# Stick-breaking attention with one sigmoid, suffix products carried over units of 512 keys, and the values taken as steps

### What does this kernel compute?

```python
def stick_breaking_attn(q, k, v):
    scale = dh ** -0.5
    for i in range(t // SB_BLOCK):
        n_keys = (i + 1) * SB_BLOCK
        q_blk = q[:, :, i * SB_BLOCK:n_keys]
        k_blk = k[:, :, :n_keys]
        v_blk = v[:, :, :n_keys]
        z = jnp.einsum('bhtd,bhsd->bhts', q_blk, k_blk).astype(jnp.float32) * scale
        strict = s_pos < t_pos
        log_beta = jax.nn.log_sigmoid(z)
        log_1m_beta = jnp.where(strict, jax.nn.log_sigmoid(-z), 0.0)
        between = lax.cumsum(log_1m_beta, axis=3, reverse=True) - log_1m_beta
        weights = jnp.where(strict, jnp.exp(log_beta + between), 0.0)
        outs.append(jnp.einsum('bhts,bhsv->bhtv', weights.astype(v.dtype), v_blk))
...
    o_c = merge_heads(o_c) * jax.nn.silu(gc)
    y = jnp.concatenate([o_a, o_b, o_c], axis=-1) @ w_out[l]
    x = x + gate[:, None, :] * y
```

### What was edited?

- The sum of weights times values is written by parts. With S the suffix product of the rests, a weight is S one key further on less S at the key itself, so the output is the sum over keys of S times (previous value - value), plus the last value of the tile. S alone is needed: one sigmoid, no multiplication into the shares, and S is what is transposed and multiplied. The mask is in the scan itself: its second operand is 1 where the key is not strictly before the query and 0 elsewhere, under a maximum.
- The steps of the values are made in the projection stage, by matmuls with a bidiagonal matrix and a carry matrix (8 matmuls of 256 to 512 columns), and the last value of each tile by 16 matmuls of one column. GpSimd builds those matrices there; it no longer pads keys.
- The work goes by pairs of heads and units of at most 512 keys: 24 units (16 pairs of tile and head pair; those with over 512 keys have two units, later keys first). A scan of a second unit starts from the first unit's last element. One activation takes both heads of a unit.
- The scores of the two heads of a pair are multiplied with 64 rows each, in the two row halves of the array; the values of two heads go to the two column halves, in turn. The residual gate's row is made in four groups of 32 output rows, copied by ScalarE and summed by one more matmul.
- The transposed products of both heads are copied by ScalarE alone. The weights of the output projection are loaded ahead of those for the residual gate's row; the splits start at other points.

```diff
--- before.py
+++ after.py
@@ -1232,32 +1232,42 @@
                 V.tensor_scalar(k.oT[first_block + nob + fb][:, 512:1024], bank(out_banks[1][2 * fb + 1]), gain, None, ALU.mult).then_inc(t_st_dve, 1)
...
 def stage_stick_projection(nc, k):
     p = k.place
-    k.sb_v = p("sb_v", [P, NT, 256], 128)
+    raw = p("sb_v_raw", [P, NT, 256], 176)
+    k.sb_dv = p("sb_v_steps", [P, NT, 256], 128)
     k.sb_gT = [p(f"sb_gT_{g}", [P, T], kb) for g, kb in enumerate((116, 124))]
-    k.sb_k = p("sb_keys_padded", [P, 4, T], 192)
-    padded = Steps(k, "sb_keys_padded")
-    jobs = token_jobs(k.c_vgc, 0, 256, lambda i: k.sb_v[:, i, :])
+    k.sb_seen = p("sb_not_strict", [P, T], 216)
+    k.sb_group_rows = p("sb_group_rows", [P, P], 221)
+    k.sb_last = k.small[:, 0:16]
+    step, carry_in = p("step_matrix", [P, P], 220), p("carry_in_matrix", [P, P], 220.5)
+    built = Steps(k, "stick_constants")
+    jobs = token_jobs(k.c_vgc, 0, 256, lambda i: raw[:, i, :])
     for g in range(2):
         jobs += feature_jobs(k.c_vgc, 256 + g * P, k.sb_gT[g], "silu", "act")
     split = {k.c_vgc: SplitWeights(nc, k, k.c_vgc, (136,))}
     proj = Projection(nc, k, "stick_proj", jobs, split=split)
+    stepped, step_st, last_mm, last_st = (k.sem(f"stick_{n}") for n in ("steps", "steps_stored", "last_rows", "last_rows_stored"))
     with nc.Block() as block:
         @block.gpsimd
         def _(pool):
-            for g in range(2):
-                pad_keys(pool, k.sb_k[:, 2 * g:2 * g + 2, :], lambda rows: k.sb_kT[g][rows, :], padded)
+            mark = lambda ins: pool.wait_ge(built.sem, built.mark(ins))
+            mark(pool.memset(step[:, :], 0.0))
+            mark(pool.affine_select(out=step[:, :], in_=step[:, :], compare_op=ALU.not_equal, fill=-1.0, base=0,
+                                    pattern=[[-1, P]], channel_multiplier=1))
+            mark(pool.affine_select(out=step[:, :], in_=step[:, :], compare_op=ALU.not_equal, fill=1.0, base=1,
+                                    pattern=[[-1, P]], channel_multiplier=1))
+            mark(pool.memset(carry_in[:, :], 0.0))
+            mark(pool.affine_select(out=carry_in[:, :], in_=carry_in[:, :], compare_op=ALU.not_equal, fill=1.0, base=-(P - 1),
+                                    pattern=[[-1, P]], channel_multiplier=1))
+            mark(pool.memset(k.sb_seen[:, 0:T - P], 0.0))
+            mark(pool.memset(k.sb_seen[:, T - P:T], 1.0))
+            mark(pool.affine_select(out=k.sb_seen[:, T - P:T], in_=k.sb_seen[:, T - P:T], compare_op=ALU.is_ge, fill=0.0, base=0,
+                                    pattern=[[1, P]], channel_multiplier=-1))
+            mark(pool.memset(k.sb_group_rows[:, :], 0.0))
+            for row in range(0, P, 32):
+                mark(pool.memset(k.sb_group_rows[row:row + 1, :], 1.0))
         @block.scalar
         def _(act):
@@ -1266,65 +1276,95 @@
         @block.tensor
         def _(pe):
+            def steps(n):
+                tiles = slice(2 * n, 2 * n + 2)
+                bank = k.banks[:, 4 + n, :]
+                nc.tensor.matmul(bank, step[:, :], raw[:, tiles, :], start=True, stop=False)
+                if n:
+                    ins = nc.tensor.matmul(bank, carry_in[:, :], raw[:, 2 * n - 1:2 * n + 1, :], start=False, stop=True)
+                else:
+                    ins = nc.tensor.matmul(bank[:, 256:512], carry_in[:, :], raw[:, 0, :], start=False, stop=True)
+                ins.then_inc(stepped, 1)
             proj.pe_split_jobs(pe, 0, 4)
-            for j in range(4, len(jobs)):
+            for j in range(4, 10):
                 proj.pe_split_jobs(pe, j, j + 1)
+            pe.wait_ge(built.sem, 13)
+            pe.wait_ge(proj.stored["act"], 4)
+            pe.wait_ge(proj.stored["dve"], 4)
+            for n in range(4):
+                steps(n)
+            for j in range(10, len(jobs)):
+                proj.pe_split_jobs(pe, j, j + 1)
+            pe.wait_ge(proj.stored["act"], 5)
+            for g in range(2):
+                for i in range(NT):
+                    c = NT * g + i
+                    ins = nc.tensor.matmul(k.banks[:, 0, c:c + 1], raw[:, i, g * P:(g + 1) * P], k.ident[:, P - 1:P], start=True, stop=True)
+            ins.then_inc(last_mm, 1)
         @block.vector
         def _(dve):
             split[k.c_vgc].split_dve(dve)
             run_stores(nc, proj, dve, "dve")
+            for n in range(4):
+                dve.wait_ge(stepped, n + 1)
+                nc.vector.tensor_copy(k.sb_dv[:, 2 * n:2 * n + 2, :], k.banks[:, 4 + n, :].rearrange("p (i f) -> p i f", i=2)).then_inc(step_st, 1)
+            dve.wait_ge(last_mm, 1)
+            nc.vector.tensor_copy(k.sb_last, k.banks[:, 0, 0:16]).then_inc(last_st, 1)
 def stage_stick_attention(nc, k):
     p = k.place
...
+    A = [p(f"sb_rest_{n}", [P, 2, 512], kb) for n, kb in enumerate((136, 140, 144))]
+    RT = [p(f"sb_restT_{n}", [P, 2, 4, P], kb) for n, kb in enumerate((88, 92, 148))]
+    items = [(i, g) for i in range(NT) for g in range(2)]
+    units = [(m, c) for m, (i, g) in enumerate(items) for c in ((1, 0) if i >= 4 else (0,))]
+    N = len(units)
+    last = [n for n, (m, c) in enumerate(units) if c == 0]
     s = lambda n: k.sem("sb_" + n)
...
+    z_mm, rest, scanned, t_mm, rt_st, pv, o_done = s("z"), s("rest"), s("scanned"), s("turned"), s("restT"), s("out"), s("out_stored")
+    k.split_out = [SplitWeights(nc, k, k.c_out[h], (176 + 16 * h,)) for h in range(2)]
     k.split_kv = SplitWeights(nc, k, k.c_kv, (40,))
     k.o_hi, k.o_lo = ([p(f"mixed_{part}_{c}", [P, KB, P], kb + 4 * c, F32R) for c in range(2)] for part, kb in (("hi", 112), ("lo", 120)))
     o_rounded, o_split = s("mixed_rounded"), s("mixed_split")
...
+    ada_gate = [p(f"ada_gate_weights_{q}", [P, KB, 512], kb) for q, kb in enumerate((56, 40))]
+    grouped = p("gate_row_groups", [P, 512], 164)
+    gate_in, bias_in, gate_mm = [s(f"ada_gate_in_{i}") for i in range(2)], s("gate_bias_in"), s("gate_groups")
+    grouped_st, gate_sum, gate_done = s("gate_groups_stored"), s("gate_row_summed"), s("gate_row_done")
+    SPLITS = ((k.split_out[0], 6, 2), (k.split_out[1], 10, 1), (k.split_kv, 20, 2))
+    GROUPS, SUMS = {13: 0, 17: 1}, {15: 0, 19: 1}
     gate_cols = lambda q: slice(q * W512, (q + 1) * W512)
+    gate_bank = k.banks[:, 7, :]
     sc = DK ** -0.5
-    def width(n):
-        return (items[n][0] + 1) * P
+    def blocks(n):
+        m, c = units[n]
+        i = items[m][0]
+        return i - 3 if c else min(i + 1, 4)
     def z(n):
-        return k.banks[:, 2 * (n % 2):2 * (n % 2) + 2, :].rearrange("p b c -> p (b c)")[:, 0:width(n)]
+        return k.banks[:, 2 * (n % 2):2 * (n % 2) + 2, 0:blocks(n) * P]
+    def out(m):
+        return k.banks[:, 6, 0:P]
     with nc.Block() as block:
         @block.sync
         def _(sp):
+            k.w.load_up_to(sp, k.c_out[1])
             sp.dma_start(k.gate_row[:, :], k.b_ada[0, 2 * D:3 * D].partition_broadcast(P)).then_inc(bias_in, 16)
...
+            for q in range(2):
+                sp.dma_start(ada_gate[q][:, :, :], k.w_ada[0][:, 2 * D + q * 512:2 * D + (q + 1) * 512].rearrange("(k p) n -> p k n", p=P)
+                             ).then_inc(gate_in[q], 16)
+            sp.wait_ge(gate_mm, 1)
             k.w.load_up_to(sp, k.c_kv)
         @block.gpsimd
         def _(pool):
-            pool.wait_ge(o_done, 4)
+            pool.wait_ge(o_done, 2)
             for n, (b, src) in enumerate(mixed_pieces(k, 0)):
                 nc.gpsimd.tensor_copy(k.o_hi[0][:, b, :], src).then_inc(o_rounded, 1)
                 pool.wait_ge(o_rounded, n + 1)
@@ -1335,135 +1375,137 @@
         @block.scalar
         def _(act):
             def sigmoids(n):
-                w = width(n)
                 act.wait_ge(z_mm, n + 1)
                 if n >= 2:
...
+                    act.wait_ge(scanned, 2 * (n - 1))
+                if n >= 3:
+                    act.wait_ge(t_mm, n - 2)
+                nc.scalar.activation(A[n % 3][:, :, 0:blocks(n) * P], z(n), ACT.Sigmoid, scale=-sc).then_inc(rest, 1)
+            def turned_rest(n):
+                act.wait_ge(t_mm, n + 1)
+                if n >= 3:
+                    act.wait_ge(pv, n - 2)
+                nc.scalar.activation(RT[n % 3][:, :, 0:blocks(n), :], k.banks[:, 4:6, 0:blocks(n) * P].rearrange("p h (j t) -> p h j t", t=P),
+                                     ACT.Copy).then_inc(rt_st, 1)
             sigmoids(0)
+            sigmoids(1)
             for n in range(N):
...
+                if n + 2 < N:
+                    sigmoids(n + 2)
+                turned_rest(n)
                 for split, first, each in SPLITS:
                     if first <= n < first + KB // each:
+                        if split is k.split_kv and n == first:
+                            act.wait_ge(gate_mm, 2)
                         split.split_act(act, blocks=range(each * (n - first), each * (n - first) + each))
+                if n in GROUPS:
```

(125 more changed lines are left out.)

16 lines of the change are left out of this document (removed).

### Where does the old version spend its time?

One profiled execution on the slowest core, in us unless ns is written; L12 is line 12 of the kernel. 1 busy time (PEld: TensorE's weight loads), 2 busy tenths in 40 slices (PEclk: granted clock), 3 DMA queues, 4 the chain that ended last, 5 costly groups with the idle time before them and its releaser, 6 DMA issues. The chain is left out here.

```text
span 1316.2 us, 16611 instructions; the slowest of 8 cores (1289.0 to 1316.2 us)
## 1 busy us (share of the span) xinstructions
PE 1111.5 (84%) x6450; PEld 897.3 (68%) x6450; DVE 628.2 (48%) x1238; ACT 460.6 (35%) x971; POOL 143.5 (11%) x181
## 2 busy tenths in 40 slices
PE   0479999979999989897788999878996799555997
PEld 0438789968999879555567888853575558555963
DVE  0670257363028542459965755463779542103320
ACT  0860243464123552235622323123666241102310
POOL 2000030000011002103742121200000000000100
PEclk9989999989998998899998999867888898877999
DMA  8800200022200020442021104520011110994982
GB/s 261 252 1 0 64 1 1 1 65 65 64 1 1 1 65 1 110 167 55 1 68 48 34 18 117 147 90 0 1 64 65 66 62 2 286 223 68 284 262 94
DMA packets 93878, 104.63 MB, mean 79 GB/s; under 512 B 34252, under 2 KB 60300, under 8 KB 93800
## 3 DMA queue, kind: packets, MB, share of 16 engines
q1 hardware_dynamic: 62120, 102.00, 25.3%
q10 hardware_dynamic: 31616, 1.56, 1.6%
q0 software_dynamic: 64, 0.02, 0.0%
HBM read 102.92 MB, written 0.64 MB: 79 GB/s over the span
## 5 line engine op out<-in xcount | busy, mean ns | idle before, releaser
L451 PE MATMUL banks<-chunk_hi,h_hi_at 128*128 128x256 f32 (+1 forms) x384 | 118.9, 310 | 3.6 <-DVE chunk_lo L549 2.6
L452 PE MATMUL banks<-chunk_lo,h_hi_at 128*128 128x256 f32 (+1 forms) x384 | 117.1, 305 | 0.0
L453 PE MATMUL banks<-chunk_hi,h_lo 128*128 128x256 f32 (+1 forms) x384 | 117.1, 305 | 0.0
L2621 PE MATMUL banks<-ffn_inT,weights_at 128*128 128x130 f32 x704 | 84.2, 284 | 36.0 <-DVE ffn_conv L2634 28.4
L2621 PEld LDWEIGHTS banks<-ffn_inT,weights_at 128*128 128x128 f32 x704 | 83.8, 200 | 36.3 <-issue 36.3
L451 PE MATMUL banks<-h_hi_at,chunk_hi 128*128 128x512 f32 x224 | 90.2, 403 | 5.2 <-DVE chunk_lo L549 3.1
L452 PE MATMUL banks<-h_lo,chunk_hi 128*128 128x512 f32 x224 | 88.3, 394 | 0.0
L453 PE MATMUL banks<-h_hi_at,chunk_lo 128*128 128x512 f32 x224 | 88.2, 394 | 0.0
L451 PEld LDWEIGHTS banks<-chunk_hi,h_hi_at 128*128 128x128 f32 x384 | 75.3, 196 | 8.4 <-DVE chunk_lo L549 3.0
L452 PEld LDWEIGHTS banks<-chunk_lo,h_hi_at 128*128 128x128 f32 x384 | 75.3, 196 | 2.5
L453 PEld LDWEIGHTS banks<-chunk_hi,h_lo 128*128 128x128 f32 x384 | 75.1, 196 | 2.6
(11 more groups left out here) (459 smaller groups left out, 2396.3 us busy)
## 6 DMA issues: line engine op xcount, KB each, us to landing
weights_at<-in_w_in SPq DMA_DIRECT2D x13, 2048.0 KB, 10.8
weights_at<-in_w_up SPq DMA_DIRECT2D x22, 1024.0 KB, 11.8
ada_weights<-in_w_ada SPq DMA_DIRECT2D x4, 2048.0 KB, 27.6
weights_at<-in_w_out SPq DMA_DIRECT2D x4, 2048.0 KB, 20.8
weights_at<-in_w_down SPq DMA_DIRECT2D x4, 2048.0 KB, 10.5
x_tiles<-in_x SPq DMA_DIRECT2D x2, 2048.0 KB, 14.0
ada_gate_weights<-in_w_ada SPq DMA_DIRECT2D x2, 2048.0 KB, 17.0
x_ring<-in_x SPq DMA_DIRECT2D x8, 512.0 KB, 4.1
```

The source lines that it names most:

```text
L451: nc.tensor.matmul(out, a_hi, b_hi, start=start, stop=False)
L452: nc.tensor.matmul(out, a_hi, b_lo, start=False, stop=False)
L453: return nc.tensor.matmul(out, a_lo, b_hi, start=False, stop=stop)
L2621: ins = nc.tensor.matmul(bank(n), w[:, b, c0:c0 + P], k.hnT[:, b, :], start=(b == 0), stop=(b == KB - 1))
```

### How fast was the old version?

| | |
|---|---|
| median of 3 runs | 1320.08 us (1315.2 to 1323.35) |
| the profiled execution | 1317.9 us, slowest core's span 1316.2 us (core 3) |
| spans of the cores | 1289.0 to 1316.2 us, mean granted clock 0.908 to 0.930 |
| PE busy over the span | 1111.5 us (84%) |
| VectorE, ScalarE, GpSimd busy | 628.2 us (48%), 460.6 us (35%), 143.5 us (11%) |
| attention stage on core 3 | 542.8 us (first scores) to 680.4 us (first product of the next stage) |
| projection stage ahead of it | VectorE busy 1.95 us, PE busy 42.57 us of the 44 us from 500 to 544 us |

### What was predicted before the run?

VectorE bounds the attention stage before, TensorE after: 84 us of work, 95 with start and stalls, saving 43 us; the TensorE-bound projection stage gains 12. Net about 31 us less: 1289 us, between 1271 and 1308.

### Faster or slower?

New time over old: 0.9547, so faster.

The changed kernel took 1261.56 us (median of four runs), the kernel before 1318.57 us in the same comparison: ratio 0.9547, 95% interval 0.9447 to 0.9646. One of its four runs was slow (1361.08 us, with one die at a granted clock of about 0.80), and the ratio goes by the three fast ones, 1253.15 to 1266.72 us. By the medians it is 57 us faster. 31 us had been forecast, and the time lies 9 us under the range.

A forecast was written before the change was run, and what follows sets the result against it.

The forecast's parts named there:

- VectorE bounds all but the first items: Attention stage before the change, 137.6 us long: VectorE busy 19.45 of 20 us, TensorE 15.91, TensorE waiting 24.1 us.
- the sum of TensorE's work, 84 us: Attention stage: transposes 22, value products 36, scores 18 and gate 8 us, with halves overlapping for scores and gate only.
- the 95 us for the stage: Attention stage after the change: TensorE's 84 us plus a slow start and small stalls, saving 43 us.
- 288 instructions at 0.124 us: Attention stage, value products on TensorE: 36 us, without overlap since their short weight loads go one after another.
- Transposes: Attention stage, TensorE: 144 transposes at 0.156 us, 22 us.
- The scores overlapped as forecast: Attention stage, TensorE: scores take 36 us without overlap of the array's halves, 18 us with it.
- The gate's row: Attention stage, residual gate's row on TensorE: 16 us without overlap of the array's halves, 8 us with it.
- about 55 us for VectorE: Attention stage, VectorE's remaining work: scans at 43.2 us, a little for 16 more starts, and 16 stores.
- allowance of 11 us for start and stalls: Attention stage: eight small units waiting on sigmoid, scan, transpose and copy, plus small stalls, taking 84 us to 95.
- The projection stage: Bound by TensorE; eight step matmuls at 0.99 us, sixteen short ones and a wait for stores add 12 us.
- The way to end slower: Halves don't overlap, TensorE has 110 us, units wait, clock falls: stage 135 us, projection 14 more, kernel 1331; slower 0.04.
- the forecast had 94 for them: Attention stage, TensorE without overlap of the array's halves: scores 36 us, transposes 22, value products 36.

### Why was the prediction wrong in its size?

**The main cause: VectorE's queue set the pace in the larger part of the stage, and it was emptied.** The forecast had VectorE as the bound and the work taken off it as the gain. This held for the later items: in the kernel before, VectorE was busy 19.45 of 20 us there. The change takes the multiplication of the suffix product into the shares (39.3 us), two maskings per tile and head (10.9 and 9.5 us) and the copies out of PSUM (7.9 us) off it. With products of the widths of that multiplication and of the maskings put back beside the scans, and nothing else altered, the attention stage took 119.0 us, against 81.6 in the changed kernel and 138.3 before: 37.4 of the 56.7 us gained are VectorE's work. With the wide product alone put back it took 99.6 us.

**A second cause, not in the forecast's account.** The forecast said that VectorE bounds all but the first items. In the kernel before it does so only from about 600 us on, with the stage's start at 542.8; in the 40 us ahead of that it was busy 12.50 and 13.51 of 20 us, and TensorE 18.78 and 17.44 (third and first number behind the lengths):

```profile
560.00:580.00 20.00, 18.78 (x72) 9.71 (x70) 12.50 (x27) 6.96 (x16) 0.85 (x2) 0.96 0.75 259
580.00:600.00 20.00, 17.44 (x75) 9.94 (x74) 13.51 (x22) 8.84 (x16) 2.74 (x2) 1.00 0.39 98
```

The two groups of the residual gate's row stand there, each 7.03 us of TensorE at a stretch, and VectorE ran dry behind each:

```profile
570.51 7.03 PE L1391 MATMUL banks<-ada_gate_weights,small 128*128 128x512 f32 x16
578.78 0.28 DVE L1450 TENSOR_TENSOR mixed_outT<-banks,sb_gT 64x128 f32<-64x128 f32 x1 [4.79 <-PE banks L1383]
581.85 7.03 PE L1391 MATMUL banks<-ada_gate_weights,small 128*128 128x512 f32 x16
590.45 0.28 DVE L1450 TENSOR_TENSOR mixed_outT<-banks,sb_gT 64x128 f32<-64x128 f32 x1 [4.70 <-PE banks L1383]
```

The kernel with VectorE's work put back keeps the change's gate row, which takes TensorE 3.8 us and 2.3 for its sums. Of the 19.3 us that it is still faster than the kernel before, 14.7 are gained by the end of the first four query tiles (46.6 against 61.3 us from the start of the stage, core 0), and none in the first two (24.2 against 23.2): they lie in the third and fourth, where the gate's row stood before. So the trace places most of the rest at the gate's row; no run tried the row alone. The share of the halves in scores and values is not a term to be added: undoing them cost 8.3 us in the changed kernel, but where VectorE sets the pace they may well be worth less.

**The step that failed: the sum of TensorE's work, 84 us, and the 95 us for the stage made from it.** The stage took 81.6 us. Two things made the terms too large, and one term was missing.

- *The column halves do overlap for the values.* The forecast held that the value products' short weight loads would go one after another, and put 288 instructions at 0.124 us, 36 us in all. In turn between the halves one took 0.064 us, 18.4 us in all, which is 18 of the 22 us by which the sum was too large. The weight loads were busy 15.4 us, against 22.2 head by head: the loads overlap as well. The Trainium skill, page "TensorEngine Tiling (Array Packing)", section "Key Properties", says that "Different tiles can execute LdWeights and Matmul in parallel"; the trace agrees, by those 15.4 and 22.2 us.
- *Pace from a merged row.* The 0.124 us is the length of a row of the timeline by its count: 14 value instructions in 1.74 us. But the slower start of the first instruction and the tail of the last record are in a row once, however many instructions it has. Three rows of the kernel before, the first two of one head each, the third of two heads:

```profile
568.75 0.87 PE L1383 MATMUL banks<-sb_weightT,sb_v 128*64 128x128 f32 x6
...
659.65 1.74 PE L1383 MATMUL banks<-sb_weightT,sb_v 128*64 128x128 f32 x14
...
676.49 3.33 PE L1383 MATMUL banks<-sb_weightT,sb_v 128*64 128x128 f32 x32
```

  Eight more instructions took 0.87 us more, 0.109 each. At that pace 288 take 31 us, so some 5 of the 18 us are this error and some 13 the overlap. The third row would be 3.70 us long at 0.109; it is 3.33, as its two heads go to two halves and overlap where they meet. Head by head in the changed kernel the pace was 0.095 for the same reason. Transposes came at 0.128 us and not 0.156, 18.4 us and not 22. The scores overlapped as forecast: 36 x 0.53 = 19 us against 18. The gate's row took 3.8 us for its 32 matmuls, where 8 were forecast: four groups overlap, not two.
- By the changed kernel's own paces the sum is 19 (scores) + 18.4 (144 transposes at 0.128) + 18.4 (288 value instructions at 0.064) + 3.8 + 2.2 (gate and its sums) = 62 us, where 84 were forecast. Yet going back to head by head costs the stage only 1.5 us for 9 us of work, since TensorE does not set all of the stage.
- *The missing term: scans wait for GpSimd.* The forecast had about 55 us for VectorE: scans at 43.2 us and a little, and stores. It gave the scans no time for meeting GpSimd. They took 61.8 us. Two scans of 512 columns take 2.43 us while GpSimd stands still, and 4.13 and 4.23 us while it subtracts the low parts of weights without a pause (core 0 of the changed kernel; the gap between the two stretches is left out):

```profile
613.61 2.43 DVE L1488 TENSOR_TENSOR_SCAN sb_rest<-sb_rest,sb_rest,sb_not_strict 128x512 f32<-128x512 f32 x2
...
619.01 4.13 DVE L1488 TENSOR_TENSOR_SCAN sb_rest<-sb_rest,sb_not_strict 128x512 f32<-128x512 f32 x2
623.06 4.23 DVE L1488 TENSOR_TENSOR_SCAN sb_rest<-sb_rest,sb_rest,sb_not_strict 128x512 f32<-128x512 f32 x2
```

```profile
618.77 9.52 POOL L549 TENSOR_TENSOR chunk_lo<-weights_at,chunk_hi 128x480 fp32r<-128x480 f32 x5 [9.76 <-ACT chunk_hi L535]
```

  With memsets in place of those subtractions the scans took 45.9 us and the stage 70.8: the subtractions cost 10.8 us. Up to 1.4 us of it is GpSimd's own end. Its last two subtractions end at 631.99 us, VectorE's last store at 630.61, and the next stage starts at 632.28 (core 0):

```profile
629.63 2.36 POOL L549 TENSOR_TENSOR chunk_lo<-weights_at,chunk_hi 128x480 fp32r<-128x480 f32 x2 [0.18 <-ACT chunk_hi L535]
630.26 0.35 DVE L1494 SCALAR_TENSOR_TENSOR mixed_outT<-banks,small,sb_gT 128x128 f32<-128x128 f32 x1 [2.73 <-PE banks L1441]
```

  So 62 us of TensorE's work, some 9 us of start and small stalls (70.8 less 62), and 10.8 us from these subtractions make the 81.6. The forecast's allowance of 11 us for start and stalls was about right; its work was 22 us too large, and the wait came on top. The two errors have opposite signs, so the 95 us was nearer than its terms were.

**The projection stage** was forecast at 12 us more. The attention stage starts 8.8 us later (mean of the cores). The eight step matmuls took some 6.5 us, not 8, since a product of 512 columns came every 0.86 us and the first carry has only 256; the last rows took 3.62 us. TensorE did not wait ahead of them.

**From the cores' mean to the slowest core.** The two stages give -56.7 + 8.8 = -47.9 us, and the mean span of the cores fell by 49.8. The two stages alone put the time at about 1271 us, the low end of the range. The rest is which core lags: in the profiled execution before, core 3 was 18 us above the mean of the cores at a granted clock of 0.908, and after it no core was more than 3 us above. Some lines of the spans and mean granted clocks of the cores, first of the kernel before and then of the changed one:

```profile
core 3: 1316.2 us, clock 0.908
...
core 5: 1291.1 us, clock 0.930
```

```profile
core 0: 1251.4 us, clock 0.926
...
core 5: 1241.5 us, clock 0.930
```

Core 3 lost its time after the changed stages: from the start of the first output stage to the end of its span it took 635.8 us, core 5 613.2. One run of the changed kernel has such a core as well (1266.72 us, a core at 0.907), and one later run of the kernel before has none: all clocks were 0.928 or higher and it took 1298.05 us, 45 us above the fastest run of the changed kernel. So about 9 of the 57 us are luck of the draw as far as these runs tell, within the interval of the ratio (1246 to 1272 us for the changed kernel).

**The way to end slower** did not come about. The forecast had it that halves which do not overlap leave TensorE with 110 us and the stage at 135. With the scores on all 128 rows and the values head by head the stage took 89.9 us, 8.3 more than the changed kernel: scores, transposes and values then make 33 + 17 + 27 = 77 us of TensorE's work, where the forecast had 94 for them.

### What carries over to other kernels?

Where one engine is busy 97% of a stretch, what leaves its queue is the gain, up to the next engine's work: take that work from starts of neighbouring rows, or from the difference of two rows of unlike counts that go to the same part of the array, never from a merged row's length by its count. Order products in turn between the array's halves, but expect the end to move only where TensorE sets the pace. And before counting on VectorE's free time, look at what GpSimd reads in the same stretch: 24 subtractions there cost 10.8 us here, more than the 8.3 us that undoing the halves in scores and values cost.

### What did the runs show of the hardware?

- A scan of VectorE that starts while a subtraction of GpSimd runs waits for it, whatever its own width. In the changed kernel (core 0) 22 of 48 scans started so and took 0.8 us more on the mean, 1.0 at most; the 18 with no subtraction beside them took their plain time. 512 columns take 2.1 us and not 1.2, and two scans of 128 columns took 2.53 us where two took 0.8 (0.40 each) with GpSimd's memsets. As the narrow scan loses as much as the wide one, it is a wait, not a slower pace. The subtractions wait in turn: five of them took 9.52 us between scans, 1.9 each, and two took 2.36 us, 1.2 each, once VectorE had no scan. The Trainium skill, page "SBUF — State Buffer", section "Who interferes with whom", says that "A DVE instruction with two SBUF inputs contends with a GpSimd instruction that reads SBUF", not with one that only writes it. The runs agree on both halves: 61.8 us of scans beside subtractions, 45.9 beside memsets. A scan whose two inputs are the same tile still waits (4.23 us for two of 512).
- The kernel before had this contention too, and its order shows who waits: the one that starts second. During 17 of its 32 scans a subtraction started, and none of these scans took longer (1,024 columns took 2.28 us with a subtraction beside them or without). The multiplication behind the scan found the subtraction running in 18 of 32 items and took 0.83 us more each time, 15 us of its 39.3: 1,023 columns took 2.04 us beside GpSimd and 1.23 once GpSimd had ended. In the changed kernel scans follow each other without that multiplication, so that now it is they that start second.

```profile
643.04 2.01 DVE L1432 TENSOR_TENSOR_SCAN sb_rest_product<-sb_rest 128x896 f32<-128x896 f32 x1
643.57 4.62 POOL L549 TENSOR_TENSOR chunk_lo<-weights_at,chunk_hi 128x512 fp32r<-128x512 f32 x2 [0.81 <-ACT chunk_hi L535]
645.08 1.97 DVE L1434 TENSOR_TENSOR sb_weight<-sb_weight,sb_rest_product 128x895 f32<-128x895 f32 x1
...
667.93 2.04 DVE L1434 TENSOR_TENSOR sb_weight<-sb_weight,sb_rest_product 128x1023 f32<-128x1023 f32 x1
...
671.58 2.28 DVE L1432 TENSOR_TENSOR_SCAN sb_rest_product<-sb_rest 128x1024 f32<-128x1024 f32 x1
673.89 1.23 DVE L1434 TENSOR_TENSOR sb_weight<-sb_weight,sb_rest_product 128x1023 f32<-128x1023 f32 x1
```
